# A query unit moved forward and input tiles on another queue, in a fused attention and pooling block

**Profiler page.** How to read it: one execution, slowest core, us unless ns; L and a number is a source line. 1 busy time by engine, 2 the same in 40 slices (tenths; PEclk the granted TensorE clock), 3 DMA queues, 4 the chain that set the end, 5 groups by cost and what they waited for, 6 DMA issues and landing times.

```text
span 342.8 us, 5616 instructions; the slowest of 8 cores (338.4 to 342.8 us)
## 1 busy us (share of the span) xinstructions
PE 328.2 (96%) x2225; PEld 304.4 (89%) x2225; DVE 223.9 (65%) x315; ACT 184.8 (54%) x333; POOL 59.6 (17%) x59
## 2 busy tenths in 40 slices
PE   4999999999999999999999999999999999999990
PEld 2799998889999999999999999999988888888890
DVE  0897955499677658485785859876856545555511
ACT  2887665663653733826647476664544363345412
POOL 0000587300000040042084502000000020020300
PEclk9999999999999999999999999999999999999997
DMA  6999974008687195365253534747776755746055
GB/s 166 343 332 309 317 226 170 7 0 181 201 294 246 63 270 176 109 170 154 108 185 124 184 113 139 210 157 256 204 217 201 226 188 184 236 164 214 0 122 122
DMA packets 19770, 62.46 MB, mean 182 GB/s; under 512 B 2720, under 2 KB 3488, under 8 KB 19616
## 3 DMA queue, kind: packets, MB, share of 16 engines
q1 hardware_dynamic: 19312, 61.83, 58.0%
q10 hardware_dynamic: 432, 0.27, 0.5%
HBM read 60.00 MB, written 2.10 MB: 181 GB/s over the span
## 4 chain that ended last, share of the span: by engine, by line
PE 78%; DVE 6%; DMA 5%; issue 4%; POOL 3%; ACT 2%; ACTq 0%; POOLq 0%; DVEq 0%
PE ps L1063 23%; PE ps L1064 23%; PE ps L1065 23%; DMA raw<-in_weights 3%; DVE wl L765 2%; DMA xt<-in_x_t 2%; PE ps L1200 1%; PE ps L1211 1%; PE ps L1213 1%; POOL sq_sum L436 1%; PE ps L1199 1%; ACT wh L502 1%; PE ps L1110 1%; PE ps L1113 1%; PE ps L1116 1%
## 5 line engine op out<-in xcount | busy, mean ns | idle before, releaser
L765 DVE TENSOR_TENSOR wl<-raw,wh 128x1024 fp32r<-128x1024 f32 x72 | 93.6, 1304 | 56.2 <-ACT wh L502 56.0
L1063 PE MATMUL ps<-act_h,wl 128*128 128x256 f32 (+1 forms) x384 | 110.1, 287 | 0.0
L502 ACT ACTIVATE wh<-raw 128x1024 fp32r<-128x1024 f32 (+1 forms) x76 | 77.7, 1037 | 59.4 <-DMA raw<-in_weights 36.6
L1065 PE MATMUL ps<-act_l,wh 128*128 128x256 f32 (+1 forms) x384 | 109.2, 284 | 0.0
L1064 PE MATMUL ps<-act_h,wh 128*128 128x256 f32 (+1 forms) x384 | 109.1, 284 | 0.0
L1063 PEld LDWEIGHTS ps<-act_h,wl 128*128 128x128 f32 x384 | 73.2, 191 | 0.2
L1064 PEld LDWEIGHTS ps<-act_h,wh 128*128 128x128 f32 x384 | 73.3, 191 | 0.0
L1065 PEld LDWEIGHTS ps<-act_l,wh 128*128 128x128 f32 x384 | 73.2, 191 | 0.0
L1063 PE MATMUL ps<-wh,act_l 128*128 128x512 f32 (+1 forms) x104 | 35.6, 342 | 0.0
L1064 PE MATMUL ps<-wh,act_h 128*128 128x512 f32 (+1 forms) x104 | 35.4, 341 | 0.0
L1065 PE MATMUL ps<-wl,act_h 128*128 128x512 f32 (+1 forms) x104 | 35.4, 341 | 0.0
(11 more groups left out here) (151 smaller groups left out, 522.7 us busy)
## 6 DMA issues: line engine op xcount, KB each, us to landing
raw<-in_weights SPq DMA_DIRECT2D x88, 512.0 KB, 4.6
h<-in_weights SPq DMA_DIRECT2D x12, 512.0 KB, 11.2
h<-in_x_own SPq DMA_DIRECT2D x4, 512.0 KB, 7.0
out<-h SPq DMA_DIRECT2D x8, 256.0 KB, 4.3
xt<-in_x_t SPq DMA_DIRECT2D x6, 256.0 KB, 12.8
raw<-in_weights SPq DMA_DIRECT2D x4, 256.0 KB, 6.1
halo_t<-in_x_halo_t SPq DMA_DIRECT2D x4, 256.0 KB, 12.6
fg<-in_fgain SPq DMA_DIRECT2D x1, 1024.0 KB, 7.7
```

The source lines that it names most:

```text
L502: return nc.scalar.activation(dst, src, ACT.Copy, scale=scale)
L765: tt(split_slot(n, wl, xw_l), raw_buf(n), split_slot(n, wh, xw_h).bitcast(F32), ALU.subtract).then_inc(w_low, 1)
L1063: mm(out_ap, x_l, y_h, start=first, stop=False)
L1065: return mm(out_ap, x_h, y_l, start=False, stop=last)
```

**Starting point.**

| what | value |
|---|---|
| time, median of 3 runs | 343.66 us (343.54 to 343.93) |
| profiled execution, its own time | 344.65 us |
| its span on the slowest core (core 2) | 342.8 us |
| TensorE (PE) busy | 328.2 us, 96% |
| VectorE (DVE), ScalarE (ACT), GpSimd (POOL) busy | 223.9, 184.8, 59.6 us |
| DMA | 62.46 MB, mean 182 GB/s |
| TensorE's waits, 0 to 110 us | 1.1 (start), 4.0 (first cast), 0.6 (rotated queries) |
| one product of a later query unit (12) and of a kv unit (36) | 0.23 and 0.12 us |

**Computes.**

```python
def reference(x, meta_tokens, norm_gain, w_in, ...):
    h = concatenate([meta, x], axis=1)             # 16 meta tokens + 2048, D_MODEL 2048
    hn = rms_norm(h, norm_gain)
    proj = hn @ w_in                               # float32
    q, k, v, g_attn, u_pool, g_pool = split(proj)  # 1024, 128, 128, 1024, 1024, 1024 columns
    a = swa_sink_attention(rope(q), rope(k), v, attn_sinks)   # window of two 64-token chunks + meta
    p = multiscale_pool(u_pool, pool_w, pool_scale)
    mix = concatenate([a * silu(g_attn), p * silu(g_pool)], axis=-1)
    h = h + mix @ w_out
    return rms_norm(h, final_norm_gain)[:, 16:]
```

**Patch.** The first unit of the second query half moves to the second place of the order, so that the first two units use the same two slices of the input; it is summed in banks 5 and 7. The loops of the first units go by slices instead of units. The first two input tiles go to SP's queue, ahead of the weight halves that use them; all later input and halo tiles are asked for at the start on GpSimd's queue. Some places in the order, and the banks of two small transposes, move along.

```diff
--- before.py
+++ after.py
@@ -76,7 +76,8 @@
     s = []
     for i in range(KV_UNITS):
         s += [("q", 0, 2 * i), ("q", 0, 2 * i + 1), ("kv", 0, i)]
-    s += [("q", 1, i) for i in range(Q_UNITS)]
+    s.insert(1, ("q", 1, 0))
+    s += [("q", 1, i) for i in range(1, Q_UNITS)]
     s += [("gate", j, i) for j in range(A_TILES) for i in range(U_UNITS)]
     s += [("u", j, i) for j in range(U_TILES) for i in range(U_UNITS)]
     s += [("gate", j, i) for j in range(A_TILES, GATES) for i in range(U_UNITS)]
@@ -90,7 +91,8 @@
 SEQUENCE = _sequence()
 UNITS = len(SEQUENCE)
 AT = {u: n for n, u in enumerate(SEQUENCE)}
-AT_Q1, AT_OUT = AT["q", 1, 0], AT["out", 0, 0]
+AT_Q1, AT_OUT = AT["q", 1, 1], AT["out", 0, 0]
+Q_BANKS = ((0, 1), (5, 7))
 PW_AT = [AT["pw", w, 0] for w in range(2)]
 U_END = [AT["u", j, U_UNITS - 1] for j in range(U_TILES)]
 GATE_END = [AT["gate", j, U_UNITS - 1] for j in range(GATES)]
@@ -162,12 +164,12 @@
 
 
 HALO_SQUARES_AT = [AT["kv", 0, g] + 1 for g in range(HALO_STEPS)]
-SQUARES_AT = [6 + i for i in range(KT // 2)]
+SQUARES_AT = [7 + i for i in range(KT // 2)]
 RSTD_AT = AT_Q1 + 2
 RSTD_ROW_AT = AT_Q1 + 4
-K_AT = AT_Q1 + 11
-Q_AT = (AT_Q1 + 9, AT_Q1 + 14)
-SCORES_AT = (29, 36, 44, 53)
+K_AT = AT_Q1 + 10
+Q_AT = (AT_Q1 + 9, AT_Q1 + 15)
+SCORES_AT = (30, 36, 44, 53)
 PROBS_AT = {(c, v): SCORES_AT[c] + 5 + 3 * v for c in range(WINDOWS) for v in range(KVH)}
 ATTEND_AT = {(c, v): SCORES_AT[c] + 8 + 3 * v for c in range(WINDOWS) for v in range(KVH)}
 PV_AT = [max(ATTEND_AT[c, KVH - 1], GATE_END[A_TILES - 1] + 2) + 1 for c in range(WINDOWS)]
@@ -186,7 +188,6 @@
 PARTS = OUTS + 1
 F_SUM, F_BASE, F_MS, F_RSTD = range(PARTS, PARTS + 4)
 FIRST = 2
-FIRST_X_ACT = 2
 WARM_UP = 4
 N_CONST = 6
 
@@ -292,7 +293,7 @@
 
         gain_in, const_in, zeroed, ident_ready, h_in = (
             sem("gain_in"), sem("const_in"), sem("zeroed"), sem("ident_ready"), sem("h_in"))
-        x_first = [sem(f"x_first{k}") for k in range(2 * FIRST)]
+        x_first = [sem(f"x_first{k}") for k in range(2)]
         w_first = [sem(f"w_first{k}") for k in range(2 * FIRST)]
         x_in = [sem(f"x_in{i}") for i in range(KT // 2)]
         raw_in = [sem(f"raw_in{i}") for i in range(EARLY_RING)]
@@ -380,18 +381,12 @@
                     sp.wait_ge(w_low, raw_freed_by(n))
                 sp.dma_start(raw_buf(n), weights[n]).then_inc(raw_in[raw_slot(n)], 16)
 
-            for n in range(FIRST):
-                for half in range(2):
-                    k, cols = 2 * n + half, ts(half, BANK)
-                    sp.dma_start(raw_buf(n)[:, cols], weights[n, :, cols]).then_inc(w_first[k], 16)
-                    if k >= FIRST_X_ACT:
-                        sp.dma_start(xt[:, k, :], x_t[n, :, half, :]).then_inc(x_first[k], 16)
+            for k in range(2):
+                sp.dma_start(xt[:, k, :], x_t[0, :, k, :]).then_inc(x_first[k], 16)
+                for n in range(FIRST):
+                    sp.dma_start(raw_buf(n)[:, ts(k, BANK)], weights[n, :, ts(k, BANK)]
+                                 ).then_inc(w_first[FIRST * k + n], 16)
             for n in range(FIRST, AT_Q1):
-                kind, _, i = SEQUENCE[n]
-                if kind == "kv":
-                    sp.dma_start(halo_t[:, ts(i, HALO_STEP), :], x_halo_t[i]).then_inc(halo_in[i], 16)
-                else:
-                    sp.dma_start(xt[:, 2 * i:2 * i + 2, :], x_t[i]).then_inc(x_in[i], 16)
                 load(n)
             consts = [(ident[:], ident_c), (rope[:], rope_c), (mask[:], mask_c), (pscale[:], pool_scale)]
 
@@ -426,6 +421,11 @@
             nc.gpsimd.memset(s_a[:], 0.0).then_inc(zeroed, 1)
             nc.gpsimd.memset(ones[:], 1.0).then_inc(zeroed, 1)
 
+            for kind, _, i in SEQUENCE[FIRST:AT_Q1]:
+                if kind == "kv":
+                    pool.dma_start(halo_t[:, ts(i, HALO_STEP), :], x_halo_t[i]).then_inc(halo_in[i], 16)
+                else:
+                    pool.dma_start(xt[:, 2 * i:2 * i + 2, :], x_t[i]).then_inc(x_in[i], 16)
             for done, (rows, i) in enumerate(SUM_ORDER):
 
                 if done:
@@ -503,15 +503,6 @@
 
             def split(n):
 
-                if n < FIRST:
-                    for half in range(2):
-                        k = 2 * n + half
-                        act.wait_ge(w_first[k], 16)
-                        cols = ts(half, BANK)
-                        copy(wh[:, n, cols], raw_buf(n)[:, cols]).then_inc((half_high, w_high)[half], 1)
-                        act.wait_ge(gain_in, 16)
-                        input_high(k)
-                    return
                 kind, a, i = SEQUENCE[n]
                 if kind == "q" and a == 0:
                     input_high(2 * i)
@@ -558,7 +549,7 @@
             def queries(g):
                 for t in range(TILES):
                     group_done(AT["q", g, Q_UNITS - 1], t, 0 if g == 0 else 3)
-                    copy(q_tok[:, t, ts(g, BANK)], ps[:, t, :]).then_inc(q_evac, 1)
+                    copy(q_tok[:, t, ts(g, BANK)], ps[:, Q_BANKS[g][t], :]).then_inc(q_evac, 1)
 
             def queries_high(g):
                 act.wait_ge(q_rot, g + 1)
@@ -672,16 +663,18 @@
 
 
             act.dma_start(gain_c[:], gain).then_inc(gain_in, 16)
-            for k in range(FIRST_X_ACT):
-                n, half = divmod(k, 2)
-                act.dma_start(xt[:, k, :], x_t[n, :, half, :]).then_inc(x_first[k], 16)
             act.wait_ge(zeroed, 1)
             nc.scalar.activation(fin[:, 0, 0:1], half_c[:, 0:1], ACT.Exp)
-            for n in range(FIRST):
-                split(n)
+            act.wait_ge(gain_in, 16)
+            for k in range(2):
+                input_high(k)
+                for n in range(FIRST):
+                    act.wait_ge(w_first[FIRST * k + n], 16)
+                    cols = ts(k, BANK)
+                    copy(wh[:, n, cols], raw_buf(n)[:, cols]).then_inc((half_high, w_high)[k], 1)
             for n in range(UNITS):
 
-                if n == AT_Q1 + Q_UNITS:
+                if n == AT["q", 1, Q_UNITS - 1] + 1:
                     queries(1)
                 for m in SPLITS_AT[n]:
                     split(m)
@@ -698,7 +691,7 @@
                     values()
                 if n == RSTD_ROW_AT + 1:
                     act.wait_ge(rstd_tp, 1)
-                    copy(rstd_row[:], ps[:, 5, U0:COLS]).then_inc(rstd_ev, 1)
+                    copy(rstd_row[:], ps[:, 6, P + U0:P + COLS]).then_inc(rstd_ev, 1)
                 if n == RSTD_AT + 2:
                     values_high()
                 if n == RSTD_AT + 4:
@@ -964,13 +957,13 @@
 
             dve.wait_ge(gain_in, 16)
 
-            for k in range(2 * FIRST):
-                n, half = divmod(k, 2)
-                dve.wait_ge((half_high, w_high)[half], n + 1)
-                cols = ts(half, BANK)
-                tt(wl[:, n, cols], raw_buf(n)[:, cols], wh[:, n, cols].bitcast(F32), ALU.subtract
-                   ).then_inc((half_low, w_low)[half], 1)
+            for k in range(2):
                 input_low(k)
+                for n in range(FIRST):
+                    dve.wait_ge((half_high, w_high)[k], n + 1)
+                    cols = ts(k, BANK)
+                    tt(wl[:, n, cols], raw_buf(n)[:, cols], wh[:, n, cols].bitcast(F32), ALU.subtract
+                       ).then_inc((half_low, w_low)[k], 1)
             for n in range(UNITS):
                 for c in range(WINDOWS):
                     if n == SCORES_AT[c] + 1:
@@ -1099,29 +1092,31 @@
             def mixes(a):
                 return lambda k, t: a[:, k, ts(t, P)]
 
-            def first_unit(n):
-
-                u_h, u_l = unit(n, BANK)
-                for half in range(2):
-                    k = 2 * n + half
-                    pe.wait_ge((half_high, w_high)[half], n + 1)
-                    pe.wait_ge(x_hi, k + 1)
-                    for t in range(TILES):
-                        mm(ps[:, t, :], own(act_h)(k, t), u_h[:, half, :], start=k == 0, stop=False)
-                    pe.wait_ge((half_low, w_low)[half], n + 1)
-                    for t in range(TILES):
-                        mm(ps[:, t, :], own(act_h)(k, t), u_l[:, half, :], start=False, stop=False)
-                    pe.wait_ge(x_lo, k + 1)
-                    for t in range(TILES):
-                        last = mm(ps[:, t, :], own(act_l)(k, t), u_h[:, half, :], start=False, stop=False)
-                last.then_inc(unit_done, 1)
+            def first_units():
+
+                for k in range(2):
+                    for n in range(FIRST):
+                        u_h, u_l = unit(n, BANK)
+                        outs = [(ps[:, bank, :], t) for t, bank in enumerate(Q_BANKS[n])]
+                        pe.wait_ge(x_hi, k + 1)
+                        pe.wait_ge((half_high, w_high)[k], n + 1)
+                        for o, t in outs:
+                            mm(o, own(act_h)(k, t), u_h[:, k, :], start=k == 0, stop=False)
+                        pe.wait_ge(x_lo, k + 1)
```

(24 more changed lines are left out.)

**Outcome.** Change in run time: +2.0%.

The changed kernel is slower: the ratio to the kernel before is 1.0197, with a 95% interval of 1.0169 to 1.0225. Three of the five runs of the changed kernel and one of the kernel before are left out, because the cores of a die ran at a lower clock in them; what remains is 349.96 and 351.02 us after, against 343.54 to 343.93 before. The profiled spans are 349.2 us after and 342.8 us before, both on core 2.

A forecast was written before the change was run, and what follows sets the result against it. Taken as bound by TensorE once started: about 3.9 us back, up to 2.4 more from a faster clock, but early supply leaves about 1.6; forecast 341.8 us, between 339.4 and 344.0.

The forecast's parts named there:

- The first product could start near 5 us.: Start-up: with the first input tile ahead of all weights, TensorE starts earlier, giving back about 3.9 us.
- If weights keep 60% of it.: Early supply, some 330 GB/s shared with GpSimd's tiles: first two units whole near 10.3 us, third 12.8, fourth near 15.3.
- a way to a slower kernel: Early units: GpSimd's queue takes half or more, TensorE pauses and stays at 0.85 us a pair; 344.8 us; slower 0.18.
- About 1.6 us stay, more if weights keep a larger share.: Gain left after early supply limits: three query units end at about 17.9 us, where the third would have ended at 19.5.
- the wait for the rotated queries: TensorE's wait near 93 us: expected to stay about as it is, 0.6 us.

The follow-up runs named there:

- the queue alone: The kernel before, old order kept, with only its eleven later input and halo tiles asked for on GpSimd's queue: 352.79 us, ratio 1.0201.

**Why the prediction was wrong.**

The main cause of the slowdown is that the input and halo tiles were moved from the weights' queue to a second one. Both queues drew on the same supply, 305 GB/s in all from 5 to 20 us (319 before), and once both were full each got as many packets as the other: from 15 to 20 us SP's queue got 225 packets and GpSimd's 223. What had been one line in the order of need became two, and transfers that nobody needed yet displaced the early weights. The third unit's weights landed at 18.8 us and TensorE began that unit at 21.3 us instead of 16.9. The old order of units with only the tiles moved to GpSimd's queue measured a ratio of 1.0201 to the kernel before, the changed kernel 1.0197, and the changed kernel with the tiles back on SP's queue 1.0036: the queue is necessary to nearly all of the loss, and enough for all of it.

The Trainium skill states, on its page "DMA: Bandwidth & Descriptors" under "Queues, rings and completion order", that each engine goes round the queues that have work, a packet at a time; the equal counts, 225 and 223, agree.

*"The first product could start near 5 us."* Right: it started at 4.84 us instead of 8.91.

*"If weights keep 60% of it."* The prediction dated the early units by giving the weights 60% of some 330 GB/s. This step failed. SP's queue got 47% of the bytes from 5 to 20 us (2.17 of 4.57 MB), and the sum was lower too at first, 223 GB/s from 5 to 10 us on the slowest core. The prediction's dates slipped with it: the first two units whole near 10.3 us (the last piece was cast at 15.73), the third unit's weights at 12.8 (18.8). The prediction had named a way to a slower kernel, that GpSimd's queue takes half or more; but at 344.8 us it was put at 1.1 us of loss, where 6.8 were measured, and a slower kernel was given a chance of 0.18.

*"About 1.6 us stay, more if weights keep a larger share."* That is, the third query unit would end at about 17.9 us instead of 19.5. With the new order and the later tiles back on SP's queue the weights shared with no second queue, and still the kernel took 346.88 us beside 345.67 before. Its cores show why. In its profile four of the eight cores (1, 2, 5 and 6) moved 329 to 344 GB/s from 5 to 10 us and began the third query unit at 13.5 to 14.8 us. Three of them ended it by 17.1 us, better than forecast; the spans of the four were 339.8 to 341.8 us. The other four, one in each pair of neighbours, moved 148 to 168 GB/s in that time, waited 3.5 to 4.3 us for the third unit's weights and began it at 16.4 to 16.9 us; their spans were 344.0 to 344.6 us. The time is that of the slowest core. Over the ten runs of that kernel the mean span of a core was 341.9 us, against 342.3 for the kernel before beside it, but the slowest core's was 345.3 against 344.0, and the two cores of a pair were 3.8 us apart instead of 1.5. So the gain was there on some cores, and the step that failed is the one rate of supply taken for all of them. Why one core of a pair was served less was not tried.

On the profiled core there was little to gain at the old pace of supply. In the kernel before, its third unit's weights were ready for TensorE at 15.93 us (the subtraction of the low part, 1.23 us from 14.70), and TensorE came for them at 16.89: behind the early wait of 4.0 us there was 0.96 us of slack. Had these weights landed at the same time, an earlier start could have brought no more than that at the third unit.

*The size of the loss.* It can be followed in the two traces, by the chain of each (start us, duration us, what). The first three query units and the first key and value unit end with this product before,

```profile
23.89 0.23 PE ps L1065
```

and with this one after:

```profile
30.08 0.12 PE ps L1058
```

That is at 24.1 and 30.2 us, 6.1 us apart. Of these, 2.9 are longer waits of TensorE (1.2 + 5.0 + 1.8 against 1.1 + 4.0 us). Most of the other 3.2 is more work at half pace: before, six pairs of products took about 0.85 us instead of 0.46 behind the one pause; after, eight pairs did behind the pause of 4.5 us, and behind the pause of 1.8 us seven single products took 0.43 us instead of 0.23. The granted clock was 0.50, which is the 1.2 GHz level, from 10 to 18 us, and 0.57 on average from 22 to 26 us. Later the wait for the rotated queries grew from 0.6 to 1.6 us, where the prediction had it unchanged, and a wait of 0.2 us for the pooled part came up; what lengthened them was not tried by itself. TensorE's last product began at 341.2 us instead of 333.6, 7.6 us later: 6.1 + 1.0 + 0.2 and a rest of 0.3. The spans differ by only 6.4 us (349.2 and 342.8), since what follows the last product was 1.2 us shorter.

*What the runs ruled out.* GpSimd's queue by itself is not the cause: with the tiles asked for all at once on ScalarE's queue instead, the packets were shared as evenly (297 to 296) and the third unit's weights could be cast only at 17.5 us. With the tiles on GpSimd's queue, each asked for two to four units ahead, and SP's weights still far ahead, the kernel stayed at 1.0176, because now an input tile landed some ten microseconds after it was asked for, beside weights that were not needed yet; with SP's weights held to the same pace the same tile took 7.3 us and the ratio was 1.0057. So pacing one of the queues was not enough, and my first wording, that asking for everything at once is the fault, was too narrow: what either queue asked for ahead of need delayed the other.

*What stays open.* The new order with all later tiles on SP's queue is still 0.36% above the kernel before (0.07 to 0.64). The spread within the pairs of cores fits that, but no run evened it out. On its slowest core the third unit began 0.4 us earlier than before, and yet the same group of four units ended at 25.3 us, 1.2 us later, with slow products behind the pause of 3.5 us. How much the moved places downstream make was not settled, nor whether GpSimd's queue has a delay of its own: with both queues paced, the first packet of a tile moved more than 4 us after it was asked for.

**What to carry to other kernels.**

When a start-up is limited by supply, one queue in the order of need is a schedule; here a second queue took half of the packets whatever its tiles were worth, so either keep the early transfers on one queue or pace all of them. Before pricing an early wait as time to win back, look at when the next few units' data were ready and when the engine came for them: the smallest gap, here 0.96 us on the profiled core, is what an earlier start can bring there at the same pace of supply. Look at every core, since the slowest sets the time and a change can help some cores and hold up their neighbours. A pause behind an early start can cost twice, in the wait and in the lower clock that follows it.

**What the runs showed of the hardware.**

With two queues both full, from 15 to 20 us, the packets were shared equally, 225 to 223 for SP and GpSimd and 297 to 296 for SP and ScalarE, so the bytes went by packet size: 0.80 to 0.73 MB and 1.09 to 0.54 MB.

Neighbouring cores can be served very unequally early on. With the new order on SP's queue, in each of the pairs 0 and 1, 2 and 3, 4 and 5, 6 and 7 one core moved 329 to 344 GB/s from 5 to 10 us and the other 148 to 168, together 488 to 505; from 3 to 5 us it had been the other way round, 99 to 143 against 268 to 298.

Asks are not always cheap for the engine that issues them. On ScalarE the first of eleven asks took 0.46 us and the longest, the sixth in line, 1.19 us; they held the engine until 9.7 us, and its first cast came at 11.1 us (from the chain of that run):

```profile
1.17 0.46 ACTq L665
...
4.24 1.19 ACTq L665
...
8.86 0.83 ACTq L663
```

The granted clock also fell for some ten microseconds while TensorE had no pause, to 0.86 on average from 28 to 38 us with the new order on SP's queue, and to 0.81 from 32 to 36 us in it. This was so on all cores in the three experiments of one chip (the new order on SP's queue, the queue alone, GpSimd's queue paced); in the two experiments of the other chip, and in the profiles of the kernels before and after, all cores were granted 1.00 in the same part of the trace. It is not put down to the changes: on the first chip the kernel before, too, had a mean granted clock of 0.983, against 0.990 on the other.
